# Seven products instead of eight for two more projections, and a finer interleaving of the state-space preparation

**Profiler page.** One profiled execution on the slowest core, in us unless ns is written; L12 is line 12 of the kernel. 1 busy time (PEld: TensorE's weight loads), 2 busy tenths in 40 slices (PEclk: granted clock), 3 DMA queues, 4 the chain that ended last, 5 costly groups with the idle time before them and its releaser, 6 DMA issues.

```text
span 1514.3 us, 23934 instructions
## 1 busy us (share of the span) xinstructions
PE 1483.1 (98%) x9302; PEld 1320.1 (87%) x9302; DVE 924.7 (61%) x2519; ACT 457.8 (30%) x1176; POOL 423.6 (28%) x456
## 2 busy tenths in 40 slices
PE   9999999999999999899999999999999999999997
PEld 7888888888778899799998888888887888999997
DVE  3968984595675246688536549618847742564434
ACT  2114444642343122210011352444524421222001
POOL 0002820021220026365420047000213200376642
PEclk9999999999999999899999999999999999999999
DMA  9533423496476459344464434234954844555541
GB/s 269 159 112 112 142 84 112 114 288 209 131 217 208 143 170 209 112 140 165 150 214 142 131 118 142 89 106 136 321 166 133 257 158 158 157 168 167 167 168 57
DMA packets 294453, 242.28 MB, mean 160 GB/s; under 512 B 31966, under 2 KB 292942, under 8 KB 293982
## 3 DMA queue, kind: packets, MB, share of 16 engines
q1 hardware_dynamic: 209392, 200.46, 42.0%
q10 hardware_dynamic: 84948, 40.29, 9.9%
HBM read 219.87 MB, written 21.12 MB: 159 GB/s over the span
## 4 chain that ended last, share of the span: by engine, by line
PE 80%; DVE 14%; ACT 2%; ACTq 1%; issue 1%; DMA 1%; POOL 0%; DVEq 0%
PE psum L629 46%; PE psum L957 24%; PE psum L653 2%; ACT arena L998 2%; PE psum L708 1%; PE psum L710 1%; DVE arena L1767 1%; PE psum L597 1%; PE psum L707 1%; DVE arena L1849 1%; PE psum L873 1%; DVE arena L1718 1%; DVE arena L1650 1%; DVE arena L1639 1%; PE psum L691 1%
## 5 line engine op out<-in xcount | busy, mean ns | idle before, releaser
L629 PE MATMUL psum<-arena 128*128 128x264 f32 x3840 | 872.9, 387 | 2.0 <-ACT arena L998 2.0
L629 PEld LDWEIGHTS psum<-arena 128*128 128x128 f32 x3840 | 725.9, 190 | 134.8 <-ACT arena L998 3.3
L957 PE MATMUL psum<-arena 128*128 128x132 f32 x3584 | 409.1, 276 | 0.2 <-ACT arena L998 0.2
L957 PEld LDWEIGHTS psum<-arena 128*128 128x128 f32 x3584 | 408.0, 190 | 0.5 <-issue 0.3
L998 ACT ACTIVATE arena<-psum 128x264 f32<-128x264 f32 (+13 forms) x532 | 202.2, 403 | 542.3 <-PE psum L629 260.6
L2279 POOL TENSOR_TENSOR arena<-arena 128x512 f32<-128x512 f32 x64 | 110.8, 1731 | 276.1 <-DVE arena L1665 276.1
L998 ACT ACTIVATE arena<-arena 128x128 f32<-128x128 f32 (+2 forms) x297 | 107.4, 436 | 112.1 <-DVE arena L2046 45.7
L2234 POOL PARTITION_BROADCAST arena<-arena x32 | 43.1, 1348 | 306.0 <-DMA arena<-sample_rows 204.5
L1849 DVE SCALAR_TENSOR_TENSOR arena<-arena 128x128 f32<-128x128 f32 x256 | 84.6, 402 | 21.5 <-ACT arena L998 19.7
L1665 DVE TENSOR_TENSOR arena<-arena 128x512 f32<-128x512 f32 x64 | 53.4, 835 | 51.8 <-PE psum L957 51.4
L2283 POOL TENSOR_TENSOR arena<-arena 128x512 f32<-128x512 f32 x64 | 83.6, 1306 | 0.0
(11 more groups left out here) (268 smaller groups left out, 1360.3 us busy)
## 6 DMA issues: line engine op xcount, KB each, us to landing
arena<-in_w_in SPq DMA_DIRECT2D x80, 1024.0 KB, 5.2
arena<-in_w_mlp_up SPq DMA_DIRECT2D x32, 1024.0 KB, 5.4
arena<-in_w_mlp_down SPq DMA_DIRECT2D x32, 1024.0 KB, 5.1
arena<-in_w_s_out SPq DMA_DIRECT2D x16, 1024.0 KB, 5.6
arena<-in_state_ret ACTq DMA_DIRECT2D x16, 512.0 KB, 7.3
out_new_ret_s<-arena ACTq DMA_DIRECT2D x16, 512.0 KB, 7.6
arena<-in_state_ssd ACTq DMA_DIRECT2D x16, 512.0 KB, 5.2
arena<-in_w_ret_out SPq DMA_DIRECT2D x8, 1024.0 KB, 5.2
```

The costliest lines, as they stand in the source:

```text
L629: mm = pe.matmul(banks[b % 4][:, 0:TOK], ring[:, c, k, (b % 2) * P:(b % 2) * P + P], rhs[:, k, :], start=(k == 0), stop=(k == 7))
L957: mm = pe.matmul(product(i), left[:, k, :], right[:, k, :], start=opens and k == 0 and (up or i in OPENS_BANK), stop=closes and k == 3 and ...
```

**Timings so far.**

| what | value |
| --- | --- |
| time, median of 3 runs | 1513.47 us (1512.6 to 1514.92) |
| the profiled execution, its own time | 1516.13 us |
| its span in the profile | 1514.3 us |
| TensorE busy (matmul) | 1483.1 us, 98% |
| VectorE busy | 924.7 us, 61% |
| ScalarE busy | 457.8 us, 30% |
| GpSimd busy | 423.6 us, 28% |
| DMA, mean | 160 GB/s |

**Computes.**

```python
D_MODEL, SEQ, DEC_BATCH, DEPTH, D_FF = 1024, 256, 8, 2, 4096

def mixer_layer(h, ...):
    xn = rmsnorm(h, p['norm1_w'])
    proj = xn @ p['w_in']
    u, z, xbc, dt, q, k, v, g, gates = jnp.split(proj, split_at, axis=-1)
    y_s5, s5_last = s5_mixer(u, ...)                       # branch A
    glu = gelu(y_s5) @ p['w_s5_out']
    y_a = glu[..., :D_MODEL] * sigmoid(glu[..., D_MODEL:])
    ...                                                    # branch B: y_ssd
    y_b = gated_group_rmsnorm(y_ssd, z, p['ssd_norm_w']) @ p['w_ssd_out']   # uses silu(z)
    ...                                                    # branch C: y_c
    merged = gate[:, :, 0] * y_a + gate[:, :, 1] * y_b + gate[:, :, 2] * y_c
    h = h + merged @ p['w_out']
    hn = rmsnorm(h, p['norm2_w'])
    h = h + square(relu(hn @ p['w_mlp_up'])) @ p['w_mlp_down']
```

**Patch.** Four things are changed. First, the units z and wo of both layers run as the MLP's chunks do: 7 times 4 products on 132 columns in each of four chunks. VectorE makes two sums of each chunk's weights and GpSimd the other two; VectorE folds the products of z (and copies M1, where ScalarE does so for wo), and ScalarE takes z's tanh from the folded pairs of blocks in SBUF rather than from PSUM. Second, sums of the right-hand side are needed for this: GpSimd makes those of xn during x1, VectorE those of the merged branches at the end of ssdo. Third, in the first chunk of wo and of the MLP the products without weight and token sums come first, in the order M1, M2, M3, M6, M5, M7, M4. Fourth, the S5 preparation during the first MLP is cut into smaller steps: the powers on VectorE, one call behind chunk 8 before, are four calls behind chunks 7 to 10, the later steps move by one to three chunks, and ScalarE's emptying of the C and state banks at chunk 10 stands ahead of the squared ReLU of chunk 9. To make room, some constant tables go (the scaled cosine and sine of k, whose scale moves into the copy; the mask of the diagonal blocks; an expansion matrix), and the tables are loaded once.

```diff
+def fast_chunk(key, rhs, ts, opens=True, closes=True, alone=True, before=None, order=IN_ORDER):
+    ...
+    operands = {M1: (quad(c, 0, 0), token_quad(rhs, 0, 0)), M2: (quad(c, 0, 1), token_quad(rhs, 1, 0)),
+                M6: (place[:, 1, :, :], t2), M5: (place[:, 0, :, :], t1),
+                M7: (quad(c, 1, 0), t3), M4: (quad(c, 1, 1), t4),
+                M3: (place[:, 2, :, :], token_quad(rhs, 1, 1))}
+    chunk_landed(pe, key)
+    for i in order:
+        left, right = operands[i]
+        if opens and (i in OPENS_BANK if order == IN_ORDER else i in (M1, M2, M3, M5)):
+            use_ended(pe, BANK_BEFORE[key][PRODUCT_PLACE[i][0]])
+        if i == M6:
+            pe.wait_ge(s2_ready, n + 1)
+        elif i == M7:
+            pe.wait_ge(s3_ready, n + 1)
+        elif i == M3:
+            pe.wait_ge(s4_ready, n + 1)
+        for k in range(4):
+            if before:
+                before(i, k)
+            mm = pe.matmul(product(i), left[:, k, :], right[:, k, :], ...)
...
-                    def in_z(b):
-                        if b == 2:
-                            s5_toeplitz(1)
-                        elif b == 5:
-                            s5_outputs(1)
-                    unit("z", xn, before=in_z)
+                    def in_z(c):
+                        def before(i, k):
+                            if k > 0:
+                                return
+                            if c == 0 and i == M6:
+                                layer_wait(pe, lyr, "t_xn_ready", 1)
+                            elif c == 0 and i == M5:
+                                s5_toeplitz(1)
+                            elif c == 2 and i == M5:
+                                s5_outputs(1)
+                        return before
+
+                    for c in range(RING):
+                        fast_chunk((lyr, "z", c), xn, tokens(t_x), before=in_z(c))
...
-                    unit("wo", m_, ready="merged")
+                    for c in range(RING):
+                        fast_chunk((lyr, "wo", c), m_, tokens(t_m), before=first_wo if c == 0 else None,
+                                   order=TOKEN_SUMS_LAST if c == 0 else IN_ORDER)
...
                     for k in range(4):
                         silu_g(k)
+                    weight_sums((lyr, "z", 0))
                     filled(dve, "Y03")
                     output_matrices(1)
+                    weight_sums((lyr, "z", 1))
...
-                    for k in range(NB):
+                    filled(dve, "K1")
+                    for c in range(RING):
+                        q, at = GROUP[lyr, "z", c], O_ZG + PAIR * c
+                        keep_first(q, at)
+                        fold_first(q, at)
+                        if c < 2:
+                            gelu_argument(2 * c)
+                        fold_middle(q, at)
+                        if c < 2:
+                            gelu_argument(2 * c + 1)
+                        fold_last(q, CHUNK[lyr, "z", c], at)
+                        if c < 2:
+                            weight_sums((lyr, "z", c + 2))
+                    for k in range(4, NB):
                         gelu_argument(k)
...
+                        if k in (3, 7):
+                            layer_wait(dve, lyr, "merged", k + 1)
+                            token_sums(m_, t_m, k // 4, s["t_m_ready"])
+                        if k in (4, 6):
+                            weight_sums((lyr, "wo", (k - 4) // 2))
-                    for k in range(NB):
-                        dve.wait_ge(proj_filled, block_at(lyr, "wo") + k + 1)
-                        V.scalar_tensor_tensor(h[:, k, :], banks[k % 4][:, 0:TOK], 0.5, h[:, k, :], ALU.mult, ALU.add)\
...
+                    for c in range(RING):
+                        q, at = GROUP[lyr, "wo", c], O_U + PAIR * c
+                        combine(q, CHUNK[lyr, "wo", c], at)
+                        weight_sums((lyr, "wo", c + 2) if c < 2 else (lyr, "mlp", c - 2))
+                        dve.wait_ge(combined, 3 * q + 3)
+                        V.scalar_tensor_tensor(pair_at(O_H, c), pair_at(O_U, c), 0.5, pair_at(O_H, c), ALU.mult, ALU.add)\
                             .then_inc(dve_drained, 1)
...
+                    pool.wait_ge(proj_filled, RAW[lyr, "x1", 3])
+                    b11, b21, b12, b22 = token_quad(xn, 0, 0), token_quad(xn, 1, 0), token_quad(xn, 0, 1), token_quad(xn, 1, 1)
+                    t1, t2, t4, t3 = (t_x[:, i, :, :] for i in range(4))
+                    chain.link(G.tensor_tensor(t1, b12, b11, ALU.subtract))
+                    chain.step(G.tensor_tensor(t3, b22, b12, ALU.subtract))
+                    chain.link(G.tensor_tensor(t2, b22, t1, ALU.subtract))
+                    G.tensor_tensor(t4, b21, t2, ALU.subtract).then_inc(s["t_xn_ready"], 1)
...
-                        elif n == 8:
-                            powers()
-                        elif n == 9:
+                        elif 7 <= n < 11:
+                            powers(n - 7)
+                        elif n == 11:
                             input_factors()
...
                     for n in range(UP_CHUNKS):
-                        if n > 0:
+                        if n > 0 and n != 10:
                             squared_relu(n - 1)
                         at_chunk(n)
-                        keep_first(n, O_HID + PAIR * n)
+                        if n == 10:
+                            squared_relu(n - 1)
+                        keep_first(GROUP[lyr, "mlp", n], O_HID + PAIR * n)
```

More of the change, by code:

```diff
@@ L81, in constant_table @@
             t[:, C_WEND + tb * RET_H + h] = gamma ** (SEQ - 1 - tb * P - row)
[L82 to L85, removed]
+    t[:, C_CAUSAL:C_CAUSAL + P] = causal[:, :P]
     t[:, C_EPS] = EPS
@@ L136 @@
 M1, M2, M6, M5, M7, M4, M3 = range(7)
+IN_ORDER = (M1, M2, M6, M5, M7, M4, M3)
+TOKEN_SUMS_LAST = (M1, M2, M3, M6, M5, M7, M4)
 PRODUCT_PLACE = {M1: (0, 0), M2: (1, 0), M6: (1, HALF), M5: (2, 0), M7: (2, HALF), M4: (3, HALF), M3: (3, 0)}
 OPENS_BANK, CLOSES_BANK = (M1, M2, M5, M4), (M1, M6, M7, M3)
[L139 to L144, removed]
+O_SQB = O_TX
@@ L158 @@
 LOADS_PER_LAYER = len(UNITS) + MLP_CHUNKS // RING
 DVE_UNITS = ["u", "wo"]
[L160 to L169, removed]
+FAST = [{"z", "wo"}, {"z", "wo"}]
+SUMS_ON_DVE = {"z", "wo", "mlp"}
+NOT_DRAINED = {"ssdo"}
+RAW, CHUNK, GROUP, DRAINED, BANK_BEFORE, SLOT_BEFORE, CHUNKS_IN_ORDER = {}, {}, {}, {}, {}, {}, []
@@ new lines, in count_uses, with new_chunk, banks_of_group @@
+def count_uses():
+    raw, drains = 0, {"act_drained": 0, "dve_drained": 0}
+    banks, slots, groups = [("x_drained", b + 5) for b in range(4)], [None] * RING, 0
+    def new_chunk(key):
+        CHUNK[key] = len(CHUNKS_IN_ORDER)
+        CHUNKS_IN_ORDER.append(key)
+        slots[key[2] % RING] = ("chunk_done", len(CHUNKS_IN_ORDER))
+    def banks_of_group(g):
+        return [("m1_kept", g + 1)] + [("combined", 3 * g + i) for i in (1, 2, 3)]
+    for lyr in range(DEPTH):
+        for name in UNITS:
+            eng = "dve_drained" if name in DVE_UNITS else "act_drained"
+            for c in range(RING):
+                SLOT_BEFORE[lyr, name, c] = slots[c]
+                if name in FAST[lyr]:
+                    new_chunk((lyr, name, c))
+                    GROUP[lyr, name, c], BANK_BEFORE[lyr, name, c] = groups, banks
+                    banks, groups = banks_of_group(groups), groups + 1
+                    if name not in NOT_DRAINED:
+                        drains[eng] += 1
+                        DRAINED[lyr, name, 2 * c] = DRAINED[lyr, name, 2 * c + 1] = (eng, drains[eng])
+                    continue
+                for b in (2 * c, 2 * c + 1):
+                    raw, drains[eng] = raw + 1, drains[eng] + 1
+                    RAW[lyr, name, b], DRAINED[lyr, name, b], BANK_BEFORE[lyr, name, b] = raw, (eng, drains[eng]), banks[b % 4]
+                    banks = [DRAINED[lyr, name, b] if i == b % 4 else x for i, x in enumerate(banks)]
+                slots[c] = ("proj_filled", raw)
+        for n in range(MLP_CHUNKS):
+            key = (lyr, "mlp", n)
+            SLOT_BEFORE[key] = slots[n % RING]
+            new_chunk(key)
+            GROUP[key] = groups
+            if n < UP_CHUNKS or n % RING == 0:
+                BANK_BEFORE[key] = banks
+            if n < UP_CHUNKS or n % RING == RING - 1:
+                banks, groups = banks_of_group(groups), groups + 1
+    return groups
@@ L309, in build_trunk @@
         bank_drained = [sem(f"bank_drained{i}") for i in range(4)]
+        s1_ready, s2_ready, s3_ready, s4_ready = [sem(f"s{i}_ready") for i in range(1, 5)]
+        products, m1_kept, combined, chunk_done = sem("products"), sem("m1_kept"), sem("combined"), sem("chunk_done")
+        of_uses = dict(x_drained=x_drained, act_drained=act_drained, dve_drained=dve_drained, proj_filled=proj_filled,
+                       m1_kept=m1_kept, combined=combined, chunk_done=chunk_done)
```

(73 more changed lines are left out.)

346 lines of the change are left out of this document (157 added, 189 removed).

**Predicted.** TensorE, busy for 98% of the span, was taken to bound the kernel. Savings of 14 us (products) and 8 (first MLP), less 7 given back, made 15 us: 1513.5 becomes 1498.5; predicted 1498 us, range 1488 to 1507.

**Outcome.** Slower: a run takes 1.3% more time than it did.

The changed kernel takes 1535.67 us (three runs, 1528.61 to 1536.5) against 1513.47 us before: the ratio is 1.0132, 95% interval 1.0084 to 1.0179. It is slower by some 22 us by the medians and 20 us by that ratio, where about 15 us less was forecast.

What follows compares the result with a forecast made beforehand.

Steps and rivals of the forecast that it cites:

- the first MLP's term: First MLP: low-clock stretch around TensorE's 7.1 us wait loses about 10 us; smaller steps and ScalarE's order save 8.
- The rival that I did name: VectorE holds TensorE 2 us at every z and wo chunk, MLP stall only moves; 1531 us; slower given chance 0.04.
- The products' term: z and wo, two layers: plain unit 29.1 us, four Strassen chunks 25.6; 3.5 us saved per unit, 14 in all.
- 7 us of new waits: Both layers: waits in z, behind z and in wo give back 3.5 us per layer, 7 us in all.
- 1.5 us of wait at the second group of S5 toeplitz products: In z: these products come 4 us earlier, their output matrices end 1.7 us later; 1.5 us new wait.
- VectorE to take back 1 us behind z: Behind z TensorE already gives way to VectorE (34.9 of 37.0 us busy); another 1 us of gain stays there.
- 1 us of wait for the token sums: In wo: the last token sums come after the last merge; counted as 1 us.
- VectorE's 14 us of new work per layer: In z: sums and folds add 14 us per layer to VectorE, busy for only 8.8 of 42.4 us, so it fits.

**Why the prediction was wrong.**

The main cause of the slowdown, from 1513.47 to 1535.67 us, is where the S5 preparation's transposes were put. During the first MLP TensorE must turn four slices of a matrix that VectorE builds in parts behind its work on the chunks. Before, a full chunk of products lay between a slice's last part and its transposes; the change put the last parts behind chunks 13, 17, 21 and 24 and the transposes ahead of chunks 14, 18, 22 and 25. The last part begins only when the weight sums (and at chunk 13 the folds) ahead of it in VectorE's order are done, and by then TensorE, which works in order too, has nothing left that it may run. It waited 9.87, 5.44, 3.37 and 8.25 us, 26.9 us in all, and came back at the low clock three times: 16 transposes took 3.6 us instead of 1.97 us, 5 us more. With these transposes moved one chunk later and nothing else touched, the kernel took 1506.8 us, 0.42% less than before the change; with the new steps alone, z and wo left as plain units, it took 1539.4 us and showed the same four waits. So the cause is shown from both sides. How long the waits are depends on GpSimd as well: with one group of its sums moved away from VectorE's parts the first wait fell from 9.9 to 5.6 us, and by an estimate from the trace some 15 of the 26.9 us are VectorE's operations stretched beside GpSimd's. But with the transposes one chunk later, where all these sums ran as they did, only 1.9 us of waiting at the transposes and 3.8 us at a fold were left.

The step that failed is the first MLP's term: "Smaller steps and ScalarE's new order should remove most of it; I count 8." What it counted did come. TensorE's wait of 7.1 us for ScalarE to empty the banks of the C matrices went, and so did the low clock behind it: the two chunks around it, 9 and 10, took 27.5 us before and 16.2 us after, 11.3 us less. (No run tells which of the two, the smaller steps or ScalarE's order, did it.) But the new places were priced at nothing: the four waits of 26.9 us and the 5 us of slow transposes are what they cost, and the MLP's chunks behind its first took 20.3 us more where 8 us less were counted. I priced what the new order removes and not what it adds. The steps had been moved on two engines, and I did not set the new places against one another, though the distance from each part to its transposes could be read from the diff alone: one chunk between them before, none after.

The rival that I did name, with the stall in the MLP moving, had the right direction and nearly the right time (1531 us), but its main price was 2 us of waits at every chunk of z and wo, and those did not come; that its time was near is luck.

The products' term was right and what survived of it smaller. Four Strassen chunks take 4 x 511.1 / 80 = 25.6 us and a plain unit 29.0 us, 3.5 us apart as said; with the old preparation put back under the new units, the kernel took 1508.93 us, 4.9 us less than before, where 14 us less 7 us of new waits were expected of the units. Term by term:

- z fell from 42.3 to 39.9 us in each layer, 2.4 us, not 3.5. I expected 1.5 us of wait at the second group of S5 toeplitz products inside z; there was none. A wait of 1.0 us (0.2 us before) stands at the other end, before the state transposes behind z, which the profile puts down to ScalarE's queue.
- I expected VectorE to take back 1 us behind z. The stretch from z's end to s5a took 18.05 us before and after. But inside s5a, still in the stretch that I had read, TensorE's wait for ScalarE grew in the first layer from 0.74 to 1.45 us; in the other kernels with the new units it was between 0.73 and 2.40 us. The second layer's s5a lost nothing. So this term is left open.
- wo with the SSD state products fell by 2.1 us. I expected 1 us of wait for the token sums behind the last merge of the branches. TensorE does wait 0.77 us, but for the last merge itself: the product ahead of it on VectorE took 1.35 us beside a weight sum of GpSimd (1.29 us), where it took 0.43 us before. So the size was met by luck and by another mechanism; no run takes the GpSimd sum away there.
- The first chunk behind wo was not counted and gave more than wo's gain back: 10.3 us for 6.6 us in the first layer, 7.55 us for 6.3 us in the second, 4.9 us against the 4.2 us that wo gained in the two layers. In both layers TensorE waits 0.95 us there for ScalarE's scaled rows. In the first, wo ends earlier, but ScalarE still has ten loads to issue before its copy of M1, which costs 2.6 us more. With these issues behind the copy, on top of the transposes one chunk later, the chunk took 7.55 us in the first layer too and the kernel 1502.69 us.

The claim that VectorE's 14 us of new work per layer fits into z held: it was busy for 23.1 of 39.9 us there.

**What to carry to other kernels.**

When work is cut into smaller steps across engines that each run in order, write down for every producer and consumer the places of both, before and after, and keep at least one full tile of independent work on the consumer between them; moving the consumer by one place took the kernel from 1535.67 to 1506.8 us here. A bottleneck engine that becomes faster at a stage brings the next stage's side work (here ten DMA issues ahead of a copy) onto its path, so look at the first tile behind the stage as well. Count VectorE's operations at their length beside GpSimd's, not alone. And price a new order by the waits it makes, not by the one wait that it was written to remove.

**What the runs showed of the hardware that was not expected.**

VectorE's operations on two SBUF tensors stretched here to the length of the GpSimd sums that had begun before them: a 128x128 product took 1.40 us beside a GpSimd sum of 1.37 to 1.44 us and 0.28 us alone, a 128x264 one 1.35 us beside a sum of 1.29 us and 0.43 us alone. With the GpSimd sums moved away one wait of TensorE fell from 9.9 to 5.6 us. The Trainium skill's page "SBUF — State Buffer", section "SBUF: two separate sides", says that VectorE and GpSimd share one pair of ports as a lock that the holder keeps for its whole instruction, also against a VectorE operation with two SBUF inputs where GpSimd's operation reads SBUF. By that rule a short VectorE operation waits for all that is left of GpSimd's, and the trace agrees (1.40 us beside 1.44 us).

A wait of TensorE cost more than its length here, and not the same in every profile. Behind waits of 5.4 to 9.9 us the 16 transposes took 3.6 to 3.7 us instead of 1.97 us in all the profiles, at a granted clock of 0.53 to 0.54 in the changed kernel (653 to 657, 687.4 to 691.1 and 748.8 to 752.5 us), near the lower level of 1.2 GHz. Behind the wait of 3.3 to 3.4 us they took 1.97 us at a granted clock of 1.00 (719.6 to 721.7 us) in the changed kernel's profile and 3.68 us in two others. In those two profiles the chunks behind the four groups were slower too, 6.66 to 7.49 us against 6.32 to 6.52 us; with the third group's transposes that makes some 4.5 us (an estimate from these durations). Shorter waits were followed by the low clock in some profiles as well: behind 2.6 and 2.8 us at the first MLP's second chunk the granted clock was 0.57 for some 3.5 us in two kernels, while behind 2.6 us in the changed kernel's profile the two chunks took 12.88 us for the 12.87 us before. The Trainium skill's page "TensorE: Matmul & The Clock Gate", section "HAM oscillation — how this bites in real kernels", tells of a kernel in which every repeated wait is followed by products at the lower clock, so that the price is paid each time anew. Three of the four groups of the changed kernel agree, and all four of the two other profiles.
